# One decoder block on one core: dense blocks' queries and top-k between the mixer's stages, w_out in chunks, two accumulators

**Profile.** One profiled execution on the slowest core, in us unless ns is written; L12 is line 12 of the kernel. 1 busy time (PEld: TensorE's weight loads), 2 busy tenths in 40 slices (PEclk: granted clock), 3 DMA queues, 4 the chain that ended last, 5 costly groups with the idle time before them and its releaser, 6 DMA issues.

```text
span 1791.2 us, 26582 instructions
## 1 busy us (share of the span) xinstructions
PE 1416.9 (79%) x7646; PEld 933.4 (52%) x7646; DVE 1361.5 (76%) x2900; ACT 668.5 (37%) x1721; POOL 633.7 (35%) x553
## 2 busy tenths in 40 slices
PE   1678696789933699888888888888888888988984
PEld 0345445458822465555555555555555555555652
DVE  4683333787877588888989889888898987877866
ACT  2012312221159545445454454545445543011011
POOL 0000000000020155365553645546555365555562
PEclk9888898889965699999999999998999999999997
DMA  9950021014340198898988989889898898989985
GB/s 365 352 211 0 12 95 59 1 60 141 106 189 0 35 357 326 310 384 303 364 325 304 386 304 367 333 313 361 304 371 333 315 369 314 409 353 363 410 348 234
DMA packets 131837, 469.61 MB, mean 262 GB/s; under 512 B 14528, under 2 KB 16320, under 8 KB 131648
## 3 DMA queue, kind: packets, MB, share of 16 engines
q0 software_dynamic: 73728, 268.47, 39.1%
q1 hardware_dynamic: 57040, 196.74, 29.0%
q10 hardware_dynamic: 1008, 3.67, 0.5%
HBM read 464.63 MB, written 4.19 MB: 262 GB/s over the span
## 4 chain that ended last, share of the span: by engine, by line
DVE 39%; PE 16%; issue 14%; DMA 13%; DVEq 8%; ACT 5%; POOL 3%; SPq 1%; ACTq 0%; POOLq 0%
DVE x_sb L1219 10%; DMA work<-in_down,staged 10%; DVE work L1206 8%; PE mm L1337 6%; DVE W L1186 5%; DVEq L1185 4%; PE mm L1432 4%; PE mm L1385 3%; ACT W L746 2%; DVE wring L867 2%; DVE W L1181 2%; POOL work L562 2%; DMA wring<-in_w_ada 1%; DMA work<-in_up,staged 1%; PE att_ps L1448 1%
## 5 line engine op out<-in xcount | busy, mean ns | idle before, releaser
L1481 PE MATMUL mm<-h2T,wring 128*128 128x256 f32 x2048 | 464.5, 380 | 11.5 <-ACT work L765 11.5
L1481 PEld LDWEIGHTS mm<-h2T,wring 128*128 128x128 f32 x2048 | 389.5, 191 | 120.3 <-issue 73.0
L746 ACT ACTIVATE W<-iota,W 128x128 bf16<-128x128 f32 x928 | 284.0, 387 | 259.6 <-DVE W L1180 259.6
L562 POOL DMA_INDIRECT work<-in_down,staged x256 | 295.9, 1156 | 237.8 <-DVE work L1206 156.9
L562 POOL DMA_INDIRECT work<-in_up,staged x256 | 300.5, 1174 | 223.7 <-DVE x_sb L1219 158.1
L1206 DVE CUSTOM_DVE_ANT_0 work<-work,x_sb 128x1024 bf16<-128x1024 f32 x256 | 303.0, 1224 | 68.3 <-DMA work<-in_down,staged 67.0
L1219 DVE SCALAR_TENSOR_TENSOR x_sb<-work,x_sb 128x1024 f32<-128x1024 f32 x256 | 329.0, 1285 | 32.0 <-DMA work<-in_up,staged 5.9
L1473 PE MATMUL tr<-W 128*128 128x32 bf16 x3072 | 99.5, 180 | 160.4 <-ACT W L750 150.4
L1473 PEld LDWEIGHTS tr<-W 128*128 128x128 bf16 x3072 | 90.8, 98 | 190.5 <-ACT W L750 172.7
L1492 PE MATMUL sc<-wring,work 128*128 128x512 f32 x256 | 146.6, 702 | 22.7 <-DVE work L1225 22.1
L787 ACT ACTIVATE work<-work 128x4 f32<-128x4 f32 x64 | 13.2, 205 | 384.4 <-DVE work L1206 384.4
(11 more groups left out here) (208 smaller groups left out, 1619.3 us busy)
## 6 DMA issues: line engine op xcount, KB each, us to landing
wring<-in_down_tiles SPq DMA_DIRECT2D x128, 512.0 KB, 8.2
wring<-in_up SPq DMA_DIRECT2D x64, 512.0 KB, 6.7
h2T<-in_up SPq DMA_DIRECT2D x64, 512.0 KB, 5.1
wring<-in_w_ada SPq DMA_DIRECT2D x48, 512.0 KB, 6.4
wring<-in_w_query SPq DMA_DIRECT2D x32, 512.0 KB, 3.3
W<-in_w_in SPq DMA_DIRECT2D x3, 2048.0 KB, 17.3
W<-in_w_out SPq DMA_DIRECT2D x1, 4096.0 KB, 15.5
work<-in_down,staged POOLq DMA_INDIRECT x256, 8.5
```

What stands on the lines that cost most here:

```text
L562: nc.gpsimd.indirect_dma_start(ring[:, r % RING], None, table, bass.IndirectOffsetOnAxis(ap=staged[:, side, r:r + 1], axis=0),).then_inc(a ...
L746: last = nc.scalar.activation(far[:, t * P:(t + 1) * P], iota[:], ACT.Square, bias=key_now[:, side, t:t + 1], scale=-1.0)
L1481: last = T.matmul(mm[:, bank, 0:DT], tile_down[slot][:, k], h2T[:, 0, k], start=(k == 0), stop=(k == KD - 1))
```

**Old kernel.**

| What | Value |
|---|---|
| time, median of 3 runs | 1789.67 us (1781.33 to 1791.98) |
| profiled execution: time / span | 1792.98 us / 1791.2 us |
| busy TensorE / VectorE / ScalarE / GpSimd | 1416.9 / 1361.5 / 668.5 / 633.7 us |
| granted TensorE clock, mean | 0.911 |
| chain that ended last, largest by line | weighted sums 10%, arriving down rows 10%, dot products 8%, queries 6%, `gate_step` 5%, modulation products (L867) 2% and arrival of their weights 1% |

**Computes.**

```python
mod = c_act @ w_ada[l] + b_ada[l]
sh1, sc1, gt1, sh2, sc2, gt2 = [m[:, None, :] for m in jnp.split(mod, 6, axis=-1)]
h = rms_norm(x, g_pre_mix[l]) * (1.0 + sc1) + sh1
y = hybrid_mixer(h, ...)          # ends in  y @ w_out
x = x + gt1 * rms_norm(y, g_post_mix[l])
h = rms_norm(x, g_pre_ffn[l]) * (1.0 + sc2) + sh2
# peer_ffn(h, w_query, sub_keys, expert_down, expert_up):
q = (ht @ w_query).reshape(T, PEER_HEADS, 2, PEER_QDIM // 2)
sc = jnp.einsum('thpd,hpnd->thpn', q, sub_keys)
sub_s, sub_i = lax.top_k(sc, PEER_TOPK)
cand_s = sub_s[:, :, 0, :, None] + sub_s[:, :, 1, None, :]
top_s, top_j = lax.top_k(cand_s.reshape(...), PEER_TOPK)
gates = jax.nn.softmax(top_s, axis=-1)
a = jax.nn.gelu(jnp.einsum('tkd,td->tk', u, xb))      # u: rows of expert_down
out = jnp.einsum('tk,tkd->td', gb * a, w)             # w: rows of expert_up
x = x + gt2 * rms_norm(y, g_post_ffn[l])
```

**Patch.** The list of stages is written out anew. The queries of dense block 0 and of dense block 1 are computed one block at a time (QB, 128 columns instead of 256) in eight groups, between stages of mixer blocks 2 and 3, with eleven of the sixteen dense top-ks; five top-ks stand behind the queries of the gathered blocks. The products ADA are spread further along the list. `w_out` is streamed through the ring in eight chunks for each block instead of lying in SBUF. In the expert loop the dot products write over the row they read, and the weighted sums go in turn to two accumulators, which are added at the end of a block.

```diff
-TK_IN_W = {NB - 2: (0, 1), NB - 1: (4, 5)}
 def steps():
-    out = [("N", 0), ("ADA_COL", SH1), ("ADA_COL", SC1)]
-    for s in range(NB):
-        out.append(("T", s))
-        if s >= 3:
-            out.append(("F1", s - 3))
-        if s >= 1:
-            out.append(("S1", s - 1))
-        if s >= 3:
-            out.append(("F2", s - 3))
-        if s + 1 < NB:
-            out.append(("N", s + 1))
-        if s >= 1:
-            out.append(("LN", s - 1))
-        out.append(("P", s))
-        if s == 0:
-            out += [("ADA_COL", GT1), ("ADA_ROW", GT1), ("ADA_COL", SH2)]
-        if s == 1:
-            out += [("ADA_COL", SC2), ("ADA_COL", GT2)]
-        if s >= 1:
-            out += [("S2", s - 1), ("G", s - 1)]
-        if s >= 2:
-            out.append(("W", s - 2))
-        if s >= 1:
-            out.append(("O", s - 1))
-        if s >= 2:
-            out.append(("W2", s - 2))
-    a, z = NB - 2, NB - 1
-    out += [("F1", a - 1), ("S1", z), ("F2", a - 1), ("Q", 0), ("LN", z), ("S2", z), ("G", z), ("W", a), ("O", z),
-            ("W2", a), ("F1", a), ("TK", 2), ("Q", 1), ("TK", 3), ("F2", a), ("W", z), ("W2", z), ("F1", z),
-            ("Q", 2), ("TK", 6), ("F2", z), ("Q", 3)] + [("TK", n) for n in range(7, DENSE_B * PH)]
-    out += [("Q", 4 + g) for g in range(4)] + [("TURN", 0), ("ADA_ROW", GT2)]
+    out = [("N", 0), ("ADA", SH1), ("ADA", SC1), ("T", 0), ("N", 1), ("P", 0)]
+    out += [("T", 1), ("S1", 0), ("N", 2), ("LN", 0), ("ADA", GT1), ("ROW", GT1), ("P", 1), ("ADA", SH2),
+            ("S2", 0), ("G", 0), ("O", 0), ("ADA", SC2)]
+    out += [("T", 2), ("S1", 1), ("N", 3), ("LN", 1), ("ADA", GT2), ("P", 2), ("S2", 1), ("G", 1), ("W", 0),
+            ("O", 1), ("W2", 0)]
+    out += [("T", 3), ("F1", 0), ("S1", 2), ("F2", 0), ("LN", 2), ("QB", (0, 0)), ("P", 3), ("TK", (0, 0)),
+            ("QB", (0, 1)), ("S2", 2), ("G", 2), ("TK", (0, 1)), ("W", 1), ("O", 2), ("TK", (0, 2)), ("W2", 1)]
+    out += [("F1", 1), ("S1", 3), ("LN", 3), ("QB", (0, 2)), ("F2", 1), ("TK", (0, 3)), ("S2", 3), ("G", 3),
+            ("TK", (0, 4)), ("W", 2), ("O", 3), ("TK", (0, 5)), ("W2", 2)]
+    out += [("F1", 2), ("QB", (0, 3)), ("TK", (0, 6)), ("QB", (1, 0)), ("F2", 2), ("TK", (0, 7)), ("W", 3),
+            ("W2", 3), ("QB", (1, 1)), ("TK", (1, 0)), ("F1", 3), ("QB", (1, 2)), ("TK", (1, 1)), ("F2", 3),
+            ("QB", (1, 3)), ("TK", (1, 2))]
+    out += [("Q", g) for g in range(4)] + [("TK", (1, h)) for h in range(3, PH)] + [("TURN", 0), ("ROW", GT2)]
     return out
...
+def chunk_plan(mm_uses):
+    out, by_dve, by_pe = [], 0, 0
     for stage, b in steps():
-        if stage == "ADA_COL":
+        if stage == "ADA":
             for m in range(KD):
-                counted += 1
-                out.append((None, counted))
+                by_dve += 1
+                out.append(("ada", b * KD + m, ("dve", by_dve)))
+        elif stage in ("W", "QB"):
+            for m in range(KD if stage == "W" else 4):
+                source = ("out", m) if stage == "W" else ("query", 4 * b[1] + m)
+                if m % 4 < 3:
+                    by_pe += 1
+                    out.append((*source, ("pe", by_pe)))
+                else:
+                    out.append((*source, mm_uses[("y", b, m // 4) if stage == "W" else ("query", b)]))
         elif stage == "Q":
-            out += [mm_uses["query", 4 * b + j] for j in range(4)]
+            out += [("query", 4 * b + j, mm_uses["query", 4 * b + j]) for j in range(4)]
     return out
+def query_order():
+    return {b if stage == "QB" else (2, b): n
+            for n, (stage, b) in enumerate((x for x in steps() if x[0] in ("QB", "Q")))}
...
-        W = sb("W", [P, KD * IN_COLS + KD * D])
+        W = sb("W", [P, KD * IN_COLS + 8192])
         win_sb = W[:, 0:KD * IN_COLS].rearrange("p (k n) -> p k n", k=KD)
-        wout_sb = W[:, KD * IN_COLS:KD * (IN_COLS + D)].rearrange("p (k n) -> p k n", k=KD)
-        w_at = [0]
+        w_at = [KD * IN_COLS]
         def from_w(n):
             w_at[0] += n
             return W[:, w_at[0] - n:w_at[0]]
-        cand = from_w(TOPK * TOPK)
+        keys_sb = from_w(HP * P).rearrange("p (h n) -> p h n", h=HP)
+        qhT = from_w(2 * 4 * 2 * P).rearrange("p (r h n) -> p r h n", r=2, h=4)
         best_d = from_w(DT).rearrange("p (u k) -> p u k", k=TOPK)
-        key_s2 = from_w(2 * P).rearrange("p (a n) -> p a n", a=2)
+        chosen_d = from_w(2 * DT)
+        gates_d = from_w(DT)
+        scratch_d = [from_w(n) for n in (TOPK * TOPK, 2 * P, 2 * TOPK * TOPK)]
+        scores_late = from_w(4 * 4 * P)
...
+        group_scores = {
+            **{(0, g): x_sb[:, 0, g * 4 * P:(g + 1) * 4 * P] for g in range(2)},
+            **{(0, g + 2): scores_late[:, g * 4 * P:(g + 1) * 4 * P] for g in range(2)},
+            **{(1, g): scores_late[:, (g + 2) * 4 * P:(g + 3) * 4 * P] for g in range(2)},
+            **{(1, g + 2): x_sb[:, 1, g * 4 * P:(g + 1) * 4 * P] for g in range(2)},
+        }
...
+        acc_odd = dot_junk.rearrange("p r n -> p (r n)").bitcast(F32)
...
+            def chunk(n):
                 if n >= WRING:
                     chunk_free(n - WRING)
-                sp.dma_start(wring[:, n % WRING], source).then_inc(chunk_in[n % WRING], 16)
+                table, at_, _ = PLAN[n]
+                sp.dma_start(wring[:, n % WRING], sources[table][at_]).then_inc(chunk_in[n % WRING], 16)
...
-            sp.dma_start(wout_sb, w_out.rearrange("(k p) n -> p k n", p=P)).then_inc(wout_in, 16)
-            bank, turn = MM["proj", NB - 1, len(PROJ) - 1]
-            sp.wait_ge(mm_full[bank], turn + 1)
             sp.dma_start(keys_sb, keys).then_inc(keys_in, 16)
-            for hp in range(HP):
-                chunk(6 * KD + hp, w_query[hp])
-            for hp in range(HP):
-                chunk(6 * KD + HP + hp, w_query[hp])
...
+            def query_block(b, g):
+                n = QN[b, g]
+                bank, turn = MM["query", (b, g)]
+                act.wait_ge(mm_full[bank], turn + 1)
+                link(nc.scalar.activation(qhT[:, n % 2, 0:2].rearrange("p h n -> p (h n)"), mm[:, bank, :], ACT.Copy))
+                act.sem_inc(mm_free[bank], 1)
+                act.sem_inc(qhT_ready, 1)
+                if (b, g) in ((0, 0), (1, 2)):
+                    act.wait_ge(x1_saved[b], 16)
+                bank, turn = MM["score", (b, g)]
+                act.wait_ge(mm_full[bank], turn + 1)
+                link(nc.scalar.activation(group_scores[b, g], mm[:, bank, :], ACT.Copy))
+                act.sem_inc(mm_free[bank], 1)
+                act.sem_inc(scores_ready, 1)
...
+                elif stage == "QB":
+                    query_block(*b)
...
+            def top_dense(b, h):
+                dve.wait_ge(scores_ready, QN[b, h // 2] + 1)
+                n = b * PH + h
+                at_ = group_scores[b, h // 2][:, h % 2 * 2 * P:(h % 2 + 1) * 2 * P]
+                top_keys([at_[:, p * P:(p + 1) * P] for p in range(2)], scratch_d)
+                top_sums(best_d[:, n], False, scratch_d[0])
+                chosen_keys(chosen4[:, :, n * TOPK:(n + 1) * TOPK], scratch_d[2])
...
-                    dve.wait_ge(down_free, unit * TOPK + (part + 1) * RING + r - 1)
-                    V.tensor_tensor_reduce(out=dot_junk[:, r % 2], in0=down_ring[:, r], in1=h2[:, b],
+                    V.tensor_tensor_reduce(out=down_ring[:, r], in0=down_ring[:, r], in1=h2[:, b],
                                            scale=1.0, scalar=0.0, op0=ALU.mult, op1=ALU.add,
                                            accum_out=dots[:, part, r:r + 1]).then_inc(down_free, 1)
                 for r in range(RING):
...
-                    dve.wait_ge(up_free, unit * TOPK + (part + 1) * RING + r)
-                    V.scalar_tensor_tensor(acc[:, 0], up_ring[:, r], coef[:, part, r:r + 1], acc[:, 0],
+                    dve.wait_ge(up_free, unit * TOPK + (part + 1) * RING + r - 1)
+                    total = acc_odd if r % 2 else acc[:, 0]
+                    V.scalar_tensor_tensor(total, up_ring[:, r], coef[:, part, r:r + 1], total,
                                            ALU.mult, ALU.add).then_inc(up_free, 1)
...
+                V.memset(acc_odd, 0.0)
                 link(V.memset(acc[:, 0], 0.0))
...
+                dve.drain()
+                V.tensor_tensor(acc[:, 0], acc[:, 0], acc_odd, ALU.add)
                 dve.drain().then_inc(y2_ready, 1)
...
+            def query_block(b, g):
                 if g == 0:
-                    pe.wait_ge(h2T_dve, DENSE_B if half == 0 else NB)
-                    pe.wait_ge(h2T_act, DENSE_B if half == 0 else NB)
+                    pe.wait_ge(h2T_dve, b + 1)
+                    pe.wait_ge(h2T_act, b + 1)
                     pe.wait_ge(keys_in, 16)
+                n = QN[b, g]
+                bank = fill(MM, mm_free, ("query", (b, g)))
                 for j in range(4):
-                    key = ("query", 4 * group + j)
+                    w = chunk()
```

(125 more changed lines are left out.)

44 lines of the change are left out of this document (20 added, 24 removed).

**Estimate beforehand.** The prediction took a prologue whose chain of waits ends in TensorE's query products, then an expert loop with VectorE almost gapless. Prologue -21 and loop -30 took 1790 to 1739 us, range 1700 to 1770.

**Outcome.** New time over old: 1.0288, so slower.

| | before | after |
|---|---|---|
| time, median | 1788.31 us (4 runs, 1781.33 to 1791.98) | 1837.9 us (4 runs, 1837.09 to 1842.75) |
| profiled execution: time / span | 1792.98 / 1791.2 us | 1837.09 / 1835.2 us |
| first tile product of the expert loop starts | 612.81 us | 697.63 us |
| from there to the end of the span | 1178.4 us | 1137.6 us |

The ratio is 1.0288, with a 95% interval of 1.0251 to 1.0325: the kernel became slower. The table splits the two profiled executions. The expert loop is 41 us shorter, as forecast in direction; all that stands ahead of it (the prologue) is 85 us longer. The profiled execution of the kernel before lay 4.7 us above its median, so a few of the 41 us may be that execution's own.

What follows compares the result with a forecast made beforehand.

Steps and rivals of the forecast that it cites:

- Half of the new work fits in idle time: +20 us: Mixer stretches from 200 us on: of 41 us of new query work, half fits where TensorE and VectorE idle; +20 us.
- Two dense groups leave the tail: -33 us: Prologue's tail after the last mixer block: two dense query groups of 16.6 us each leave it; -33 us.
- The modulation products find more room: -8 us: Prologue: modulation products, read as 5% of the chain, move to stretches where VectorE has more room; -8 us, an estimate.
- The loop: -30 us: Expert loop: two accumulators save 0.8 us per four sums, -38 us in 48 of 64 parts, counted as -30 us.
- The rival that was named: Mixer: eleven top-ks of 8.9 us between stages hold it up for all 98 us, ending near 1825; slower: chance 0.06.

**Why the prediction was wrong.**

The time was forecast at 1739 us (1700 to 1770): the prologue, which is all that stands ahead of the expert loop, at 21 us less, and the loop at 30 us less. Measured were 1837.9 us against 1788.31 us before; in the profiled executions the prologue is 85 us longer and the loop 41 us shorter.

**The main cause.** The order of the stages makes the prologue longer, not the operations: the new operations run in the old order took 1764.09 us, with a prologue 4.3 us longer than before, and in the new order the prologue is 80.5 us longer than in the old one. The largest part is due to the top-ks. Every engine takes its list in order, and seven of the eleven top-ks in the mixer stand ahead of a VectorE operation that TensorE waits for. Beside one of the seven TensorE has a query group to compute, and that stretch takes 10.84 us with the top-k and 10.74 us without; the other six cost their 9 us each. With the eleven left out, the kernel took 1781.9 us, 56 us less. With three of them moved by one place, behind the operands of the `w_out` products instead of ahead of them, it took 1809.98 us, 28 us less, with nothing left out, and TensorE's waits ahead of those products fell from 37.1 to 11.7 us.

**"Half of the new work fits in idle time: +20 us."** This is the step that failed most: it let the new queries fill idle time between the mixer's stages at half their price, and put the eleven top-ks there at nothing. From the end of block 2's projections to the end of the last `w_out` products the stretch went from 221 us (172.9 to 394.0) to 289 us (196.1 to 485.2): +68 us. The forecast took TensorE's 14.5 idle microseconds of 70 and VectorE's 18 as room. But much of that idle time was waiting inside a chain: one engine is idle because the other is working for it. The three moved top-ks show it: ahead of the instruction that TensorE waits for they lay on the chain, behind it they did not. On the chain of waits as the profile follows it, seven top-ks take 62.8 us against 17.7 us for two before, and the query groups of this stretch 44.5 us against 18.9 us: +70.7 us, close to the +68. What the places of the queries cost was read from the chain alone and not tested by a run of its own.

**"Two dense groups leave the tail: -33 us."** The tail is the row of query groups between the mixer's last `w_out` products and the loop. The two groups left it, but three of the eight new groups of 128 columns stand behind the last `w_out` products in the new list (487.8 to 518.4 us, 30.6 us). From the end of those products to the end of the queries the tail went from 105.4 to 99.4 us: -6 us. The list in the diff shows it; the sum treated all eight groups as part of the mixer. Moving top-ks out of the tail could save little: before, ten of them ran there beside the query groups, where TensorE's products follow each other on the chain.

**"The modulation products find more room: -8 us."** They were moved later along the list and cost 21 us: with them alone put back to their old places, the kernel took 1816.23 us, 22 us less, and its loop started 21.1 us earlier. In the new list two sets of eight products (1.14 us each) stand between short steps of the mixer and a third ahead of block 1's projections; TensorE waits 20.8, 11.7 and 8.3 us at those places. The 5% of the chain that the forecast read for these products does not stand on the profile's page: that has 2%, and 1% for the arrival of their weights. This is the same mistake once more: a stretch with a low busy share was taken for one with room on the path.

**"The loop: -30 us."** A second accumulator was to let the weighted sums follow each other faster. The mechanism was right, and by the times so was the size: with the loop's changes alone the kernel took 1755.12 us, 32 us less than before. In the profiled executions the loop is 39 us shorter with them alone and 41 us in the changed kernel, against an execution of before that lay 4.7 us above its median. That 30 came so near is in part luck. The sums start 1.20 us apart, not 1.15, so four gain 0.5 us and not the 0.8 us counted, which over the 48 parts counted is 24 us and over all 64 is 32 us; VectorE's wait for gathered down rows, for which the forecast had no gain, also fell, from 67.0 to 47.4 us in the changed kernel and to 48.9 us with the loop's changes alone, for a reason that no run separates (the dot products written over their rows were not timed alone). The Trainium skill, page "VectorE: DVE Perf Modes", section "The DRAIN you can't avoid", reports eight copies that took the same 13.88 us with a semaphore behind each as with one behind the last only. These sums of 1,024 columns behave otherwise, though here a semaphore stands behind each in both kernels and only the wait differs: they start 1.36 to 1.39 us apart with a wait for the one before, and 1.20 us apart with a wait for the one before that.

**The rival that was named.** The prediction named top-ks that hold up the mixer as its strongest way to the other side, with 1825 us, and gave a slower kernel a chance of 0.06. It charged all eleven top-ks to the path, 98 us; seven are on it, six of these cost time, and two had been on it before. What brought the time above 1825 us all the same are other costs: the tail's 27 us that were not gained, the 26 us of queries on the mixer's chain and the modulation's 21 us. So the 1825 us lie near the measured 1837.9 us because its errors cancelled in part. To tell the likeliest case from the rival, one had to walk through the new list at each top-k and ask what VectorE's next instruction is and who waits for it; for five of the eleven the answer was harmless.

The Trainium skill, page "Perfetto Trace Analysis", section "Optimization Strategies", advises, when the matmul engine is idle waiting for others, to work on the engines that block it. The runs agree: TensorE's waits for VectorE ahead of the attention scores, the queries and the `w_out` products went from 24.3 to 87.5 us, and taking three top-ks out of the way of the last of these gave 28 us. That took a change in the order of VectorE's list, and none in its amount.

**What to carry to other kernels.**

Idle time inside a chain of short steps need not be free room: before filling it, ask of each piece what stands behind it in the same engine's list, and who waits for that. Here the same 9 us piece, a top-k, cost about 9 us ahead of the operation that releases a 16 us stage of another engine, and nothing just behind it (three moved: 28 us). And a change with two independent parts is worth timing part by part: here the loop's part alone gives 32 us, which the other part hid.

**What the hardware showed unexpectedly.**

A wait can cost TensorE more than its length. The same 64 query matmuls took 9.98 us behind a wait of 13.1 us for VectorE, and 7.15 us when they followed another query group. Busy time and granted clock (PEclk) of the start and the end of the first group, and of the second, in the changed kernel:

```profile
434.70:437.70 3.00, 3.00 (x14) 3.00 (x15) 1.98 (x2) 0.79 (x1) 0.00 (x0) 0.50 0.00 0
...
441.20:444.70 3.50, 3.48 (x32) 3.29 (x30) 0.00 (x0) 0.00 (x0) 0.00 (x0) 1.00 0.65 179
498.80:506.00 7.20, 7.15 (x65) 6.96 (x63) 4.75 (x26) 2.91 (x5) 0.55 (x1) 1.00 0.68 220
```

Behind the wait the group begins at a granted clock of 0.50, the lower of the two levels (1.2 GHz), with 14 matmuls in 3.00 us; it ends at 1.00 (2.4 GHz), with 32 in 3.50 us, and the second group runs at that level throughout. The page "TensorE: Matmul & The Clock Gate" of the Trainium skill, section "Part 1: The HAM clock gate (the "warmup" mystery)", puts it so: "the default state is throttled, and activity releases the throttle"; these two rows agree. It is a second-order cost here, 2.8 us for such a group beside a wait of 13 us, and it varies: the first query group of dense block 0 took 9.4 us in this kernel and 7.4 us in the one with three top-ks moved, behind the same idle time of 1.82 us.
